# Depthwise convolution as TensorE matmuls on re-fetched rows, with the prefix tiles and the out stage in a new order

**Profile.** One profiled execution on the slowest core, in us unless ns is written; L12 is line 12 of the kernel. 1 busy time (PEld: TensorE's weight loads), 2 busy tenths in 40 slices (PEclk: granted clock), 3 DMA queues, 4 the chain that ended last, 5 costly groups with the idle time before them and its releaser, 6 DMA issues.

```text
span 530.2 us, 9715 instructions; the slowest of 8 cores (522.3 to 530.2 us)
## 1 busy us (share of the span) xinstructions
PE 462.3 (87%) x2962; PEld 420.3 (79%) x2962; DVE 405.8 (77%) x620; ACT 271.9 (51%) x463; POOL 50.7 (10%) x43
## 2 busy tenths in 40 slices
PE   1719979998699999999987987899999999999991
PEld 0419979997598988888977766799999999999990
DVE  1787799968988799999994485688667776876537
ACT  1306759443457467666656725543635354353514
POOL 0002000000231131322300001200000000000003
PEclk9999988787677688889989999999999999999997
DMA  8999877562466556653323871399769977886302
GB/s 215 328 315 336 274 213 239 176 222 81 139 220 205 166 188 199 197 160 119 120 82 119 302 234 61 89 333 321 259 219 297 312 247 238 273 276 212 107 0 80
DMA packets 30148, 108.32 MB, mean 204 GB/s; under 512 B 3457, under 2 KB 4114, under 8 KB 29842
## 3 DMA queue, kind: packets, MB, share of 16 engines
q1 hardware_dynamic: 29106, 104.04, 60.5%
q10 hardware_dynamic: 992, 3.67, 2.0%
HBM read 106.64 MB, written 1.05 MB: 203 GB/s over the span
## 4 chain that ended last, share of the span: by engine, by line
PE 58%; DVE 16%; issue 13%; ACT 5%; DMA 4%; DVEq 1%; ACTq 1%; POOLq 0%; POOL 0%; SPq 0%
PE bank L1699 22%; PE bank L1348 9%; PE bank L1349 8%; PE bank L1350 8%; DMA ada<-ada 4%; DVE conv L1114 4%; DVE lo L865 2%; PE bank L1524 2%; PE bank L1434 2%; PE bank L1611 1%; DVE acc L882 1%; DVE e_ka L1158 1%; PE bank L1511 1%; PE bank L1363 1%; DVE e_la L1130 1%
## 5 line engine op out<-in xcount | busy, mean ns | idle before, releaser
L865 DVE TENSOR_TENSOR lo<-raw,hi 128x1024 fp32r<-128x1024 f32 x123 | 149.1, 1230 | 52.6 <-ACT hi L560 52.6
L560 ACT ACTIVATE hi<-raw 128x1024 fp32r<-128x1024 f32 x123 | 126.9, 1050 | 61.3 <-PE bank L1350 47.1
L1699 PE MATMUL bank<-h_hi,hi 128*128 128x256 f32 x352 | 98.4, 280 | 4.0 <-POOL h_lo L546 2.3
L1699 PE MATMUL bank<-h_hi,lo 128*128 128x256 f32 x352 | 98.0, 278 | 0.0
L1699 PE MATMUL bank<-h_lo,hi 128*128 128x256 f32 x352 | 97.9, 278 | 0.0
L1699 PEld LDWEIGHTS bank<-h_hi,hi 128*128 128x128 f32 x352 | 66.1, 188 | 5.7 <-issue 4.5
L1699 PEld LDWEIGHTS bank<-h_lo,hi 128*128 128x128 f32 x352 | 66.6, 189 | 0.9
L1699 PEld LDWEIGHTS bank<-h_hi,lo 128*128 128x128 f32 x352 | 66.2, 188 | 0.0
L1038 DVE SCALAR_TENSOR_TENSOR pacc<-ada_sb,cact,pacc 128x1024 f32<-128x1024 f32 x42 | 53.9, 1282 | 10.9 <-DMA ada_sb<-ada 9.7
L1114 DVE SCALAR_TENSOR_TENSOR conv<-u,vecs_sb,conv 128x256 f32<-128x256 f32 x120 | 56.5, 521 | 0.0
L1348 PE MATMUL bank<-h_hi,hi 128*128 128x256 f32 (+1 forms) x136 | 43.0, 316 | 3.5 <-DVE lo L865 3.3
(11 more groups left out here) (230 smaller groups left out, 970.6 us busy)
## 6 DMA issues: line engine op xcount, KB each, us to landing
ada_sb<-ada SPq DMA_DIRECT2D x48, 512.0 KB, 5.4
raw<-wfi SPq DMA_DIRECT2D x44, 512.0 KB, 4.9
raw<-wfo SPq DMA_DIRECT2D x22, 512.0 KB, 4.7
raw<-win SPq DMA_DIRECT2D x21, 512.0 KB, 5.9
ada<-ada SPq DMA_DIRECT2D x16, 512.0 KB, 6.6
raw<-xt SPq DMA_DIRECT2D x14, 512.0 KB, 4.1
raw<-xn SPq DMA_DIRECT2D x14, 512.0 KB, 4.2
raw<-wout SPq DMA_DIRECT2D x8, 512.0 KB, 3.8
```

Of the source, the lines that this page charges most:

```text
L560: act.activation(hi[:, n % SPLIT], raw[:, n % RAW], ACT.Copy).then_inc(split_hi, 1)
L865: dve.tensor_tensor(lo[:, n % SPLIT], raw[:, n % RAW], hi[:, n % SPLIT].bitcast(F32), ALU.subtract).then_inc(split_lo, 1)
L1699: ins = pe.matmul(bank[f % 3][:, o:o + OWN], w_part[:, s, c], h_part[:, k], start=o == k == n == 0, stop=k == KD - 1 and n == 2, skip_grou ...
```

**Old kernel.**

- time, median of 3 runs: 531.86 us (531.04 to 534.48)
- the profiled execution: 531.74 us, span of its slowest core 530.2 us
- spans of the 8 cores: 522.3 to 530.2 us
- PE busy: 462.3 us (87%)
- DVE busy: 405.8 us (77%)
- ACT busy: 271.9 us (51%)
- POOL busy: 50.7 us (10%)
- chain that ended last: PE 58%, DVE 16%, issue 13%, ACT 5%, DMA 4%
- costliest VectorE groups: lo (second parts) 149.1 us, conv 56.5 us, pacc 53.9 us

**Computes.**

```python
h = rms_norm(x, g_mix[l]) * (1.0 + sc1) + sh1
cv, cg, q, k, v, og, a_low = jnp.split(h @ w_in[l], split_pts, axis=-1)

u = cv * jax.nn.sigmoid(cg)
u = causal_depthwise_conv(u, conv_w[l], conv_b[l])      # 512 channels, 31 taps
y_conv = jax.nn.silu(layer_norm(u, ln_g[l], ln_b[l]))

log_a = jax.nn.log_sigmoid(a_low @ w_a2[l] + b_a2[l]) / GATE_TAU
o = gla_chunked(qh, kh, vh, ah)                         # state over all earlier tokens
y_gla = rms_norm(o, gla_norm_g[l]).reshape(b_sz, t_len, D_GLA_V) * jax.nn.silu(og)

x = x + gt1 * (jnp.concatenate([y_conv, y_gla], axis=-1) @ w_out[l])
...
x = x + gt2 * ((jax.nn.silu(gate) * up) @ w_ffn_out[l])
```

**Change tried.** The convolution goes from VectorE to TensorE. GpSimd writes the input u of each group of 128 channels to DRAM and fetches it back four times, with its rows shifted by 0 to 3 tokens, so that a 128-row tile holds 32 channels at 4 shifts; a matmul with a 128 x 32 matrix of taps then does 4 taps of 32 channels, and 8 groups of taps times 4 channel parts make the 32 matmuls of one of the 4 channel groups. Groups 0 and 1 are computed among the core's own projections, 2 and 3 in tiles 2 and 3. ScalarE adds the bias while it evacuates. The layer norm is spread over later tiles. VectorE takes from GpSimd the remainder of the gate (la_lo) and the scaling of qd; e_ka comes before the second part of the next tile, tile 1 is started among the own levels, the modulation steps are spread anew, and the out stage projects the convolution's rows before the attention of the own chunks.

```diff
-BESIDE_OWN = ({0: [("sh2", 0), ("sh2", 1)], 7: [("sh2", 7)]} | {n: [("sh2", n + 1)] for n in range(1, 6)}
-              | {n: [("sc2", n - 11)] for n in range(11, 17)})
-GT1_LATE = 1
-BESIDE_TILE = {2: [("sc2", 6)], 3: [("sc2", 7)]} | {i: [("gt1", i - 4)] for i in range(4, 4 + KD - GT1_LATE)}
+BESIDE_OWN = {n: [("sh2", k)] for k, n in enumerate((0, 1, 4, 6, 7, 9, 11, 13))}
+GT1_LATE = 2
+BESIDE_TILE = ({1: [("sc2", 0)], 2: [("sc2", 1)], 3: [("sc2", 2), ("sc2", 3)], 4: [("sc2", 4)], 5: [("sc2", 5), ("sc2", 6)],
+                7: [("sc2", 7)], 9: [("gt1", 0), ("gt1", 1)], 10: [("gt1", 2)], 11: [("gt1", 3)], 12: [("gt1", 4)], 13: [("gt1", 5)]})
...
-WV_AFTER = ["xn3", "xn5", "xn7", "xn9"]
+GROUPS, PARTS = 8, 4
+SHIFTS = 4
+STEP = P // SHIFTS
+CONV_AFTER = {"cg3": 0, "v1": 1}
+CONV_TILE = {2: 2, 3: 3}
+CONV_BUFFER = [0, 0, 1, 2]
+SUM_TILE = 8
+WV_AFTER = ["xn5", "xn7", "xn9", "xn10"]
...
+    d_cw = dram("cw", [CT, P, W])
+    d_u = dram("u_rows", [CT, P, TH + 1], kind="Internal")
...
-        e_ka = r_wka.put("e_ka", [2, KA])
+        u4 = [r_wka.put("u4a", [PARTS, TH - 2])]
+        cw = [r_wka.put("cwa", [PARTS * GROUPS, STEP])]
+        e_ka = r_wka.restart().put("e_ka", [2, KA])
...
+
+            def rows_away(j):
+
+                proj_v.wait(pool, f"uh{j}")
+                proj_v.wait(pool, f"cv{j}")
+                zero_p.wait(pool, "u")
+                pool.dma_start(d_u[j], u[:, j]).then_inc(rows_out[j], 16)
+
+            def rows_again(j):
+
+                b = CONV_BUFFER[j]
+                if j == 0:
+                    wk_v.wait(pool, f"lo{KD - 1}")
+                    cb_p.wait(pool, "cb")
+                elif j == 1:
+                    conv_p.wait(pool, "c0")
+                else:
+                    gl_p.wait(pool, f"lev{L[-1]}")
+                pool.dma_start(cw[b][:].rearrange("p a m -> p (a m)"), d_cw[j]).then_inc(rows_back[b], 16)
+                pool.wait_ge(rows_out[j], 16)
+                for s in range(SHIFTS):
+                    pool.dma_start(u4[b][s * STEP:(s + 1) * STEP], d_u[j].rearrange("(q c) t -> c q t", q=PARTS)[:, :, s:s + TH - 2]
+                                   ).then_inc(rows_back[b], 16)
+
+            rows_away(0)
+            rows_again(0)
+            rows_away(1)
+            rows_away(2)
+            rows_again(1)
+            rows_away(3)
+            rows_again(2)
+            rows_again(3)
             set_v.wait(pool, "ksum")
             for i in range(PT + LAG):
-                if 1 <= i <= PT:
-
-                    j = i - 1
-                    pool.wait_ge(e_gh, i)
-                    if j == 0:
-                        gl_v.wait(pool, f"pick{L[-1]}")
-                    if j >= 2:
-                        pool.wait_ge(ep_r, j)
-                    pool.tensor_tensor(la_lo[:, j % 2], e_la[:, j % 2], la_hi[:, j % 2].bitcast(F32), ALU.subtract).then_inc(ep_gl, 1)
-                if i == 1:
-
-                    gl_p.wait(pool, "diag1")
-                    gl_a.wait(pool, "ecum")
-                    qd_p.done(pool.tensor_tensor(qd[:], qd[:], g_ecum[:].rearrange("p (a o t) -> p a o t", a=A, o=1)
-                                                 .to_broadcast([P, A, 2, C]), ALU.mult), "qd")
                 if 2 <= i:
...
-                    if i < 2:
-                        through(act, STREAM[n - 1 - SPLIT])
-                    elif i == 2:
+                    if i == 0:
+                        for j in range(CT):
+                            act.wait_ge(rows_out[j], 16)
+                    elif i == 4:
                         gl_p.wait(act, f"lev{L[-1]}")
-                    squares = hi[:, (n - 1) % SPLIT] if i < 2 else e_sqo[:]
-                    e_sq.done(act.activation(squares, raw[:, n % RAW], ACT.Square, accum_out=e_ssq[:, i:i + 1]), "sq")
+                    e_sq.done(act.activation(e_sq0[:] if i < 4 else e_sqo[:], raw[:, n % RAW], ACT.Square, accum_out=e_ssq[:, i:i + 1]), "sq")
                 else:
...
+
+            def conv_out(j):
+
+                b = bank[6 if j < 2 else 3]
+                conv_p.wait(act, f"c{j}")
+                conv_a.done(act.activation(conv[:, j], b[:, j % 2 * OWN:(j % 2 + 1) * OWN], ACT.Identity, bias=vec("conv_b", j)), f"c{j}")
+
             for n, name in enumerate(FIRST):
...
+                if n and FIRST[n - 1] in CONV_AFTER:
+                    conv_out(CONV_AFTER[FIRST[n - 1]])
...
                 j = i - 1
+                if i - 1 in CONV_TILE:
+                    conv_out(CONV_TILE[i - 1])
+                if i in (7, 11):
+                    conv_norm((7, 11).index(i))
...
                     act.activation(la_hi[:, j % 2], e_la[:, j % 2], ACT.Copy).then_inc(e_gh, 1)
                 for name in {PT - 1: ["og0"], PT: ["og1", "og2"]}.get(i, []):
                     first_part(name)
-                if i + 1 < PT:
+                if 1 < i and i + 1 < PT:
                     for part in range(2):
...
+                if i < 2:
+                    for part in range(2):
+                        earlier_rstd(i + 1, part)
...
+            conv_norm(2)
             own_gate_out(1)
...
             first_part("wo0")
-            conv_norm(0)
+            own_gate_out(2)
             first_part("wo1")
...
             s_a.done(act.activation(state0[:], bank[2][:, 0:KT * DV].rearrange("p (f v) -> p f v", f=KT), ACT.Copy), "s")
-            conv_norm(1)
-            conv_norm(2)
...
-            own_gate_out(3)
...
-                    ins = dve.tensor_scalar(sh_bc[:, k], ones[:], mods["m_sh1"][:, k:k + 1], None, ALU.mult)
-                gain_v.done(ins, "sh_bc")
+                gain_v.done(dve.tensor_copy(sh_bc[:], mods["m_sh1"][:].rearrange("p (k o) -> p k o", o=1).to_broadcast([P, KD, P])),
+                            "sh_bc")
...
-                      10: lambda: (own_levels(2, 4), second_shift()), 12: lambda: own_levels(4, 6), 13: lambda: own_levels(6, 7)}
+                      10: lambda: own_levels(2, 4), 12: lambda: own_levels(4, 6), 13: lambda: own_levels(6, 7), 16: second_shift}
...
-                    dve.wait_ge(ep_r, PT)
-                    for j in range(CT):
-                        conv_v.wait(dve, f"{j}t{TAPS - 1}")
+                    conv_a.wait(dve, f"c{CT - 1}")
...
+                elif step == 1:
                     for to, of, name in ((csq[0], csq[1], "q01"), (csq[2], csq[3], "q23"), (csq[0], csq[2], "squares")):
                         ln_a.wait(dve, f"q{CT - 1}")
                         if name == "squares":
                             ln_v.wait(dve, "q23")
                         ln_v.done(dve.tensor_tensor(to, to, of, ALU.add), name)
-                elif step == 1:
...
+                elif step == 2:
...
-            def convolve(first, count):
-
-                for n in range(first, min(first + count, TAPS * CT)):
-                    k, j = divmod(n, CT)
-                    tap = vec("taps", k * CT + j)
-                    if k == 0:
-                        proj_v.wait(dve, f"cv{j}")
-                        ins = dve.tensor_scalar(conv[:, j], u[:, j, 0:OWN], tap, vec("conv_b", j), ALU.mult, ALU.add)
-                    else:
-                        conv_v.wait(dve, f"{j}t{k - 1}")
-                        ins = dve.scalar_tensor_tensor(conv[:, j], u[:, j, k:k + OWN], tap, conv[:, j], ALU.mult, ALU.add)
-                    conv_v.done(ins, f"{j}t{k}")
 
...
             def earlier_gate(i):
 
                 gate = e_la[:, i % 2]
+                e_g.wait(dve, "abs", i)
                 if i >= 2:
-                    dve.wait_ge(ep_gl, i - 1)
-                e_g.wait(dve, "abs", i)
+                    dve.wait_ge(ev_gl, i - 1)
                 ev_g.done(dve.tensor_scalar(gate, bank[i % 2][:, 0:DK], 0.0, 1.0 / GATE_TAU, ALU.min, ALU.mult), "min")
-                some_convolution(0)
                 e_g.wait(dve, "ln", i)
                 ev_g.wait(dve, "min", i)
                 ev_g.done(dve.scalar_tensor_tensor(gate, e_tmp[:], -1.0 / GATE_TAU, gate, ALU.mult, ALU.add), "la")
 
-            def some_convolution(place):
-
-                convolve(some_convolution.done, CONV_STEPS[place])
-                some_convolution.done += CONV_STEPS[place]
-            some_convolution.done = 0
-
-            for i in range(PT + LAG):
+            def earlier_gate_rest(i):
+
+                dve.wait_ge(e_gh, i + 1)
+                if i >= 2:
+                    dve.wait_ge(ep_r, i)
+                dve.tensor_tensor(la_lo[:, i % 2], e_la[:, i % 2], la_hi[:, i % 2].bitcast(F32), ALU.subtract).then_inc(ev_gl, 1)
+
+            def earlier_keys(i):
+
+                e_sq.wait(dve, "rstd", i)
+                through(dve, f"xt{i}")
+                if i >= 2:
+                    dve.wait_ge(ev_k, i - 1)
+                    dve.wait_ge(ep_t, i - 1)
+                if i == 0:
+                    gain_v.wait(dve, "cb")
+                    conv_p.wait(dve, "c1")
```

(227 more changed lines are left out.)

22 lines of the change are left out of this document (5 added, 17 removed).

**Effect.** Change in run time: +2.3%.

The changed kernel takes 543.82 us (median of 4 runs, 543.1 to 546.45) against 531.45 us for the kernel before in the same comparison: a ratio of 1.0231 with a 95% interval of 1.0164 to 1.0299. It is slower by about 12 us. The profiled execution took 546.45 us, its slowest core (core 3) spans 544.9 us. In some executions the cores of one die show a lower granted clock; where an experiment was caught so, the text compares single cores that granted 0.96 or more.

A forecast was written before the change was run, and what follows sets the result against it. Bounds: TensorE in the own projections, VectorE's waits in the tile loop, the convolution's layer norm after it. 531.9 - 19 (tiles) - 10 (tail) - 4 (tile 1 earlier) - 3 (modulation) + 11 (matmuls) = 507 us; 491 to 524, 8 in 10.

The forecast's parts named there:

- the fetches would mostly land in time: Before the convolution matmuls: the shifted rows fetched from DRAM should mostly arrive in time; the sum held no term for waiting.
- the way to a slower kernel: 128 matmuls serial at half clock, 62 us, plus some 5 us fetch wait: 563 us; slower by over 1%: 0.07.
- A tile was to take 7.5 us instead of 9.1: Loop over earlier tiles: without VectorE's 4.0 us of taps, 1.6 us off each of 12 tiles, 19 us.
- half a modulation step: VectorE in the tile loop: about half a modulation step more, besides about 0.5 us for the gate remainder.
- The price of the matmuls: 128 added matmuls of 256 columns: 31 us serially, put at 11 with four column groups, 6 in projections, 5 in tiles 2 and 3.
- The rival: Convolution on TensorE: the 128 matmuls run one after another at half clock, 62 us; slower by over 1%: 0.07.
- The end of the block: After the tile loop: the convolution's layer norm and the remaining taps leave the tail, some 10 us saved.

**Why the prediction was wrong.**

**The main cause of the slowdown: TensorE waits for the fetched rows.** The forecast said that the fetches would mostly land in time, and priced their wait at nothing; only the way to a slower kernel held 5 us for one of them. In the changed kernel TensorE stands still for 9.5, 2.0 and 10.2 us in front of three of the four groups of matmuls, and runs those groups in 5.1 to 5.35 us, where at the full clock one takes 3.66. With the same 128 matmuls reading operands that lie in SBUF anyway, and no fetch, the kernel took 518.8 us instead of 543.8. These 25 us are more than the whole slowdown of 12 us. That run takes the load of the fetches off the DMA engines as well, but from 60 to 190 us the changed kernel's TensorE waits for no other DMA.

The step that failed was to see a distance in the program and not the chain in it. Between the input of group 0 and its matmuls lie five projections, but also a write to DRAM that lands 5.9 us after its issue, four issues on GpSimd, and fetches whose last one lands 10.7 us after it was issued: 79.3 to 98.4 us, while TensorE was free at 89.1. Group 2 was worse by design: its buffers lie where the attention levels of the core's own tokens lie, so its fetch is issued only after the last level's matmuls, from 145.2 on, and lands at 159.5, while TensorE reached it at 149.6. Group 1 shares its buffers with group 0, so its fetches are issued only when the matmuls of group 0 are done, from 104.3 on. When groups 2 and 3 were computed one tile later, that wait went and the kernel took 538.8 us; the 5.0 us gained are half of the wait, since the tiles that then hold the groups grew.

The Trainium skill, on the page "DMA: Bandwidth & Descriptors", section "Anatomy of one DMA — SWDGE (gpsimd) path", fits a transfer issued by GpSimd with about 2.0 us and its bytes at 436 GB/s; by that a fetch of 142 KB would take an estimated 2.3 us. Here the measurement decides: the eight fetches of groups 0 and 1 landed 8.2 us after issue at the median, 10.7 at most, and the DMA engines were busy 0.80 of the time from 66 to 110 us. What makes them that long, the load or something else, no run here separates.

**A tile was to take 7.5 us instead of 9.1; it took 9.6.** The forecast took 1.6 us off each of twelve tiles, 19 us in all. Over the nine tiles from the e_ka of tile 4 to that of tile 13 (e_ka, the scaled keys, comes once a tile), where no fetch is waited for, the median of the eight cores is 82.6 us before and 86.8 after, 9.2 and 9.6 us a tile (85.3 and 89.1 us on the two profiled slowest cores); without the fetches it is 86.6. This error is apart from that of the fetches: without them the kernel still takes 12 us more than the 507 that were forecast, although the first e_ka then comes 5 us earlier than before, where the forecast's sum had it 3 us later.

Two things were wrong. First, VectorE's 4.0 us of taps per tile were counted as if the path held them all. With 30 of 31 taps left out of the old kernel a tile still takes 8.0 us: 3.88 us run from the gate's last step over ScalarE, the remainder, the decay sums on TensorE and their exponential to e_dec, the decayed keys, and VectorE waits 1.9 us of them, a wait in which taps had stood for nothing. Second, the new order fills the other half of that loop, for which the forecast had half a modulation step and nothing for the layer norm's parts. Between e_dec and the next gate VectorE now also has a second modulation step (1.28 us, tiles 5 and 9), a part of the layer norm (1.1 to 1.4 us, tiles 4, 6, 8 and 12) and the scaling of qd (1.2 us, tile 8). The timeline of VectorE in the changed kernel, two tiles (start, length, idle before): one with a single step, 8.9 us from e_ka to e_ka, and the one before it, with the layer norm's subtraction, 10.3 us.

```profile
206.63 0.49 DVE L1187 SCALAR_TENSOR_TENSOR e_ka<-bank,e_rstd,cb 128x272 f32<-128x272 f32 x1
...
209.95 1.62 DVE L914 TENSOR_TENSOR lo<-raw,hi 128x1024 fp32r<-128x1024 f32 x1 [0.39 <-ACT hi L595]
211.49 0.47 DVE L1203 SCALAR_TENSOR_TENSOR e_lo<-e_dec,e_rstd,e_hi 128x256 fp32r<-128x256 f32 x1
211.88 1.41 DVE L1128 SCALAR_TENSOR_TENSOR conv<-bank,conv 128x256 f32<-128x256 f32 x4
214.25 0.43 DVE L1165 TENSOR_SCALAR e_la<-bank 128x256 f32<-128x256 f32 x1 [0.96 <-ACT e_tmp L736]
...
216.95 0.50 DVE L1187 SCALAR_TENSOR_TENSOR e_ka<-bank,e_rstd,cb 128x272 f32<-128x272 f32 x1
...
222.62 1.27 DVE L1086 SCALAR_TENSOR_TENSOR pacc<-ada_sb,cact,pacc 128x1024 f32<-128x1024 f32 x1
223.81 0.41 DVE L1165 TENSOR_SCALAR e_la<-bank 128x256 f32<-128x256 f32 x1
...
225.84 0.50 DVE L1187 SCALAR_TENSOR_TENSOR e_ka<-bank,e_rstd,cb 128x272 f32<-128x272 f32 x1
```

With the fetches gone and the modulation steps of the tiles cut to 64 of 1024 columns, the kernel took 510.3 us instead of 518.8, and a tile with two steps 7.8 us instead of 9.8. So the instructions that VectorE has in that loop cost their own length in four of the seven tiles with a step. With the steps cut, the nine tiles still take 81.0 us (median of the cores), where the old kernel without the taps takes 73.4 on the cores that granted 0.96 or more; how the layer norm's parts, the scaling of qd and TensorE's clock share this rest, no run separates. After some of TensorE's waits for e_ka its granted clock is lower. On the core shown above TensorE waits 1.72 us in the tile that begins at 206.63, and its matmuls behind that start 0.12 us apart; in the next tile it waits 2.59 us, and they start 0.21 us apart, the lower of its two levels. Four of the nine single tiles in the changed kernel grant 0.68 to 0.84.

```profile
217.59 0.42 PE L1593 MATMUL bank<-eye_sb,e_ka 128*128 128x128 f32 x1 [2.59 <-DVE e_ka L1187]
...
219.03 0.41 PE L1612 MATMUL bank<-e_lo,hi 128*128 128x256 f32 x1
219.24 0.41 PE L1612 MATMUL bank<-e_hi,lo 128*128 128x256 f32 x1
```

Putting the gate's remainder back on GpSimd won nothing (521.0 against 518.8 us).

**The price of the matmuls came out near by luck.** 11 us were forecast for 128 of them; at the full clock they are busy for 14.6 us, in the changed kernel for 19.3. The forecast read 0.12 us from the state product's rows as one matmul of 128 columns, and so 31 us for 128 matmuls of 256 columns one after another. The program has 32 matmuls there and the trace 64 rows, two to a matmul, so by that reading it is some 61 us. The forecast's step from 31 to 11 us is an overlap of 2.8, and the matmuls overlap about four times (below); the two errors nearly cancel. On the path the matmuls cost less than their price: with 16 instead of 128 of them, cores that granted 0.96 or more spanned 512 to 517 us, and with all, 510 to 518. The rival, that they run one after another and cost 62 us, is ruled out.

**The end of the block came out as forecast.** The layer norm and the rest of the taps were to give 10 us between the loop and the feed-forward part; from e_ka of tile 13 to the first feed-forward matmul the traces show 77.8 us before and 68.5 after, 9.3 us less. The order of the out stage changed as well, and no run separates the two.

**What to carry to other kernels.**

When work moves to another engine through a fetch, write the chain from the last write of its input to the landing of its last byte as a sum of measured issue and landing times, and find the instant at which the using engine arrives; a buffer that is free only late (here one that shares its place with other data) sets the issue, whatever the order of the program says. Work that fills a wait of an in-order engine costs little to keep and gives little when it is removed: look at what ends the idle time around it before counting its length as a gain. And what is then put elsewhere into the same serial loop can cost its full length, as it did here in four of seven tiles.

**What the runs showed of the hardware.**

Matmuls of 32 output columns that go to four different column parts in turn overlap. A group's 32 matmuls of 256 columns are 64 rows of the trace and take 3.66 us (172.38 to 176.04 us, granted clock 1.00), 0.057 us a row. Rows of 256 columns that run one after another, four matmuls with 128 output columns each, take 0.22 us a row at the same clock:

```profile
144.45 1.89 PE L1512 MATMUL bank<-qd,g_k 128*128 128x256 f32 x8
```

So about four ran at a time. The Trainium skill, "TensorE: Matmul & The Clock Gate", section "Why this matters for your kernels", says that matmuls with few output columns run concurrently if each output lies at another multiple of 32 partitions of PSUM, and gives 2.38 times for three such tiles; the trace agrees in kind, with about 3.8 times here for four parts.

VectorE's split remainder takes 1.62 us instead of 1.22 when GpSimd's add for the key sum runs beside it; with the convolution's operands in SBUF and no fetch, on core 2, the add runs from 200.42 to 201.14 and the subtraction starts at 200.61:

```profile
200.42 0.72 POOL L572 TENSOR_TENSOR e_ksum<-e_ksum,e_dec 128x256 f32<-128x256 f32 x1 [7.67 <-DVE e_dec L1188]
...
197.79 1.21 DVE L908 TENSOR_TENSOR lo<-raw,hi 128x1024 fp32r<-128x1024 f32 x1
...
200.61 1.62 DVE L908 TENSOR_TENSOR lo<-raw,hi 128x1024 fp32r<-128x1024 f32 x1 [0.39 <-ACT hi L589]
```

The first row is GpSimd's timeline, the other two are VectorE's. The Trainium skill, "SBUF — State Buffer", section "SBUF: two separate sides", says that an operation of VectorE with two inputs in SBUF and one of GpSimd that reads SBUF lock each other out of a port pair; the 0.4 us agree with that in kind. In the new order the add comes right after e_dec in every tile and so meets that subtraction each time; with the gate's remainder back on GpSimd the add ran before e_dec (199.33 to 200.06, core 2), and the subtraction at 201.98 took 1.23 us.

Giving TensorE more to do among the projections did not slow them: with the convolution's operands in SBUF and no fetch it was busy 43.99 of the 44 us from 66 to 110 us on core 2 and granted 1.00, where the kernel before granted 0.96 on that core with 38.98 us busy, and e_ka of tile 0 started at 116.4 us instead of 119.0, with 64 matmuls more ahead of it. Modulation steps of this stage moved as well, so the 2.6 us are not traced to one cause; with 4 matmuls instead of 32 in each group e_ka of tile 0 started at 117.8 us.
